# Encoder trunk on one core: the order of the first loads, and a wait in front of the first projection weights

## The diff under test

The first loads are issued in the order x half 0, norm weights, x half 1, tables. The first layer's norm weights are no longer loaded at the head of the layer loop, and the queue no longer waits there for the second x half before it issues the projection weights. The semaphore `gain_free` loses its first increment, and its waits are counted down by one.

```diff
             for t in range(TT):
                 sp.dma_start(x[:, t, :], A["x"].rearrange("b (t p) d -> p (b t) d", p=P)[:, t, :]).then_inc(x_in[t], 16)
                 if t == 0:
-                    sp.dma_start(tab[:, :], A["tables"]).then_inc(tab_in, 16)
+                    sp.dma_start(gain_mix[:, :], A["norm_mix"][0:1, :].broadcast_to((P, D))).then_inc(gain_mix_in, 16)
+            sp.dma_start(tab[:, :], A["tables"]).then_inc(tab_in, 16)
...
             for l in range(DEPTH):
-                sp.wait_ge(gain_free, l * 2 + 1)
-                sp.dma_start(gain_mix[:, :], A["norm_mix"][l:l + 1, :].broadcast_to((P, D))).then_inc(gain_mix_in, 16)
-                if l == 0:
-                    sp.wait_ge(x_in[TT - 1], 16)
+                if l:
+                    sp.wait_ge(gain_free, l * 2)
+                    sp.dma_start(gain_mix[:, :], A["norm_mix"][l:l + 1, :].broadcast_to((P, D))).then_inc(gain_mix_in, 16)
                 for u in range(8):
...
-            sp.wait_ge(gain_free, DEPTH * 2 + 1)
+            sp.wait_ge(gain_free, DEPTH * 2)
             sp.dma_start(gain_mix[:, :], A["norm_final"].unsqueeze(0).broadcast_to((P, D))).then_inc(gain_mix_in, 16)
...
-            dve.sem_inc(gain_free, 1)
             norm_rows(0)
```

## What the kernel has to compute

```python
# SEQ = 256 tokens, D = 1024, 2 layers, float32
for l in range(DEPTH):
    h = rms_norm(x, norm_mix[l])          # x * rsqrt(mean(x^2) + eps) * norm_mix[l]
    proj = h @ w_in[l]                    # 1024 x 4352: q, k, v of two attentions, and gates
    dq, dk, dv, wq, wk, wv, gates = split(proj)
    o_diff = diff_attention(dq, dk, dv, ...)     # 4 heads, T5 bias
    o_win = window_attention(wq, wk, wv, ...)    # 8 heads, T5 bias, sink
    merged = gate_diff * (o_diff @ w_branch_diff[l]) + gate_win * (o_win @ w_branch_win[l])
    x = x + merged @ w_out[l]
    x = x + hier_moe(rms_norm(x, norm_ffn[l]), ...)  # 32 experts, hidden 512, top 2 of a group
out = rms_norm(x, norm_final)
```

## Baseline

| what | value |
|---|---|
| time, median of 3 runs | 1406.31 us (1402.35 to 1406.63) |
| the profiled execution, its time | 1400.52 us |
| the profiled execution, its span | 1398.6 us |
| PE busy | 989.7 us (71%) |
| DVE, ACT, POOL busy | 377.5, 280.3, 93.9 us |
| DMA moved | 473.26 MB, mean 338 GB/s |
| chain that ended last | DMA 45%, PE 31%, SPq 11%, DVE 7%, ACT 4% |

### Its profile

One profiled execution on the slowest core, in us unless ns is written; L12 is line 12 of the kernel. 1 busy time (PEld: TensorE's weight loads), 2 busy tenths in 40 slices (PEclk: granted clock), 3 DMA queues, 4 the chain that ended last, 5 costly groups with the idle time before them and its releaser, 6 DMA issues.

```text
span 1398.6 us, 21084 instructions
## 1 busy us (share of the span) xinstructions
PE 989.7 (71%) x9385; PEld 655.4 (47%) x9385; DVE 377.5 (27%) x743; ACT 280.3 (20%) x664; POOL 93.9 (7%) x58
## 2 busy tenths in 40 slices
PE   6998997765566655565599899885666556656555
PEld 3987855442333333242388776553333333334223
DVE  2566524211111111101236672331111111110111
ACT  2556202110001101011235650220110101101001
POOL 3054100000000000000002530000000000000000
PEclk9999999998888888789799999898988878888987
DMA  9933546999999999999973354489999999999991
GB/s 325 377 129 120 196 176 234 417 424 422 417 424 420 419 421 421 421 422 420 381 268 146 121 185 192 181 348 425 421 417 423 422 419 423 420 419 423 419 418 61
DMA packets 81115, 473.26 MB, mean 338 GB/s; under 512 B 3985, under 2 KB 6126, under 8 KB 64382
## 3 DMA queue, kind: packets, MB, share of 16 engines
q1 hardware_dynamic: 79472, 466.45, 82.3%
q0 software_dynamic: 1456, 5.35, 1.3%
q10 hardware_dynamic: 94, 0.07, 0.0%
HBM read 470.78 MB, written 1.07 MB: 337 GB/s over the span
## 4 chain that ended last, share of the span: by engine, by line
DMA 45%; PE 31%; SPq 11%; DVE 7%; ACT 4%; issue 1%; POOL 0%; DVEq 0%; ACTq 0%
DMA ring<-in_w_exp_up_dram 44%; SPq L445 11%; PE psT L696 8%; PE psA L771 4%; PE psS L780 4%; PE psA L629 2%; PE psA L630 2%; PE psA L631 2%; PE psA L638 2%; ACT h L950 2%; DVE nmx L1200 1%; PE psS L822 1%; DVE h L1189 1%; DVE mx L1193 1%; PE psT L704 1%
## 5 line engine op out<-in xcount | busy, mean ns | idle before, releaser
L696 PE MATMUL psT<-ring,late 128*32 128x256 f32 x1408 | 109.1, 478 | 108.1 <-DMA ring<-in_w_exp_up_dram 108.1
L1428 DVE TENSOR_TENSOR late<-moe,psT 128x128 f32<-128x128 f32 x64 | 18.3, 286 | 540.0 <-ACT moe L1086 540.0
L696 PE MATMUL psT<-ring,hT 128*32 128x256 f32 x1408 | 106.6, 470 | 76.4 <-DMA ring<-in_w_exp_up_dram 75.2
L696 PEld LDWEIGHTS psT<-ring,late 128*32 128x32 f32 x1408 | 59.7, 137 | 156.5 <-issue 144.2
L1086 ACT ACTIVATE moe<-psT 128x128 f32<-128x128 f32 x64 | 17.7, 277 | 539.1 <-PE psT L696 539.1
L631 PE MATMUL psA<-hT_hi_r,ring_r 128*128 128x256 f32 x448 | 125.7, 281 | 0.0
L696 PEld LDWEIGHTS psT<-ring,hT 128*32 128x32 f32 x1408 | 58.8, 135 | 121.7 <-issue 105.8
L1433 DVE COPY hT<-psT 32x256 f32<-32x256 f32 x128 | 54.3, 424 | 165.0 <-PE psT L704 164.2
L704 PE MATMUL psT<-ring,late 128*32 128x256 f32 x1408 | 85.1, 382 | 16.4 <-ACT late L1088 16.4
L582 POOL TENSOR_TENSOR ring_r<-ring,gate_hi_r 128x1024 fp32r<-128x1024 f32 x32 | 76.9, 2412 | 176.0 <-ACT gate_hi_r L1002 176.0
L696 PE MATMUL psT<-late 128*32 128x256 f32 x640 | 48.5, 470 | 53.4 <-DMA late<-in_w_exp_up_dram 53.4
(11 more groups left out here) (209 smaller groups left out, 1361.4 us busy)
## 6 DMA issues: line engine op xcount, KB each, us to landing
ring<-in_w_exp_gate_dram SPq DMA_DIRECT2D x44, 2048.0 KB, 34.4
ring<-in_w_exp_up_dram SPq DMA_DIRECT2D x44, 2048.0 KB, 30.8
ring<-in_w_exp_down_dram SPq DMA_DIRECT2D x44, 2048.0 KB, 34.6
late<-in_w_exp_up_dram SPq DMA_DIRECT2D x21, 2048.0 KB, 30.6
late<-in_w_exp_gate_dram SPq DMA_DIRECT2D x21, 2048.0 KB, 34.1
late<-in_w_exp_down_dram SPq DMA_DIRECT2D x21, 2048.0 KB, 34.4
ring<-in_w_in_dram SPq DMA_DIRECT2D x16, 2048.0 KB, 19.7
ring<-in_w_out_dram SPq DMA_DIRECT2D x4, 2048.0 KB, 7.9
```

The lines of the kernel that those rows point to most:

```text
L696: m = pe.matmul(psT[SLOTS * g:SLOTS * (g + 1), b, 0:2 * P], x_cols(k), gu[:, :, k, g * P:(g + 1) * P], start=(k == 0), stop=(k == KD - 1))
```

## Timing with the edit

The kernel needs nearly the same time, 0.31% more.

The changed kernel is slower: 1407.33 us against 1401.50 us for the kernel before (medians of 22 runs each), ratio 1.0031, 95% interval 1.0021 to 1.0040. By the ratio that is 4.3 us of 1401.5, between 2.9 and 5.6; the two medians alone lie 5.8 us apart, and the text goes by the ratio with its interval. The 1406.31 us that stood ahead of the prediction was the median of three runs of the same kernel before, whose 22 runs lie between 1399.90 and 1406.83 us.

A forecast was written before the change was run, and what follows sets the result against it. The prediction took the kernel to be bound, where the change acts, by the inputs of the first projection product. Both coming sooner start it about 1.9 us earlier: 1406.3 - 1.9 = 1404.4 us, range 1401 to 1407.6 us.

The forecast's parts named there:

- There is a hole to fill: Early loads: DMA moved only 88 GB/s between 9 and 10 us, so weights issued sooner could use that time.
- The weights land at about 15 us: First projection weights: issued near 2.7 us, streaming behind 1.9 MB of x, norm weights and tables, landing at about 15 us.
- The norm weights landed at 11.18 us: First normalization, kernel before: said to have stood until 11.18 us for the norm weights, which were issued last.
- The second half of x lands 1 us later: Early loads: with norm weights ahead of it, the second x half lands about 1 us later than 8.5 us.
- The transposed activations are complete at about 15.4 us: Other input of the first product: squares, root, reciprocal, scaling, transposes and copy after the second x half end at about 15.4 us.
- The strongest way to the other side: Early loads: weight packets share engines, second x half or identity lands 4 us later, time about 1408 us; slower given 0.04.
- The 32 products take what they took: First projection products: an unstated assumption that their time stays as in the kernel before, 13.97 us.
- The lag of the start reaches the end in full: First product to end: expert stream and second layer move with the start, so its shift of about 1.9 us is kept.

## Review

### Why the prediction was wrong

The prediction was 1404.4 us, 1.9 us under the 1406.31 us of three runs, most likely within 0.3%. Measured were 1407.33 us against 1401.50 us, a ratio of 1.0031, so slower. The number lies in the range of 1401 to 1407.6 us only because the base of three runs was 4.8 us high; that is luck. From 1401.5 us the same step gives 1399.6 us and an upper end of 1402.8 us. The direction was wrong.

**The main cause.** The first projection weights landed at 19.71 us instead of 17.21 us although they were issued at 2.63 us instead of 8.48 us. What held them were GpSimd's small constant loads, by the packet records the two of 8 KB and 32 KB that spread one short row over 128 partitions. Their packets stood on a DMA engine for 3.2 us on average (1.4 us in the kernel before) at 7 to 13 us, with the tables and weights queued behind, and eleven of the 16 shares of the weights landed only from 17.82 to 19.71 us. With these loads issued only after the first weights, and the rest of the change as it is, the weights landed at 14.57 us, DMA moved 389 to 410 GB/s from 8 to 12 us instead of 71 to 195, and the time was 0.9994 of the kernel before (0.9980 to 1.0008) instead of 1.0031 (1.0021 to 1.0040).

The page "DMA: Bandwidth & Descriptors" of the Trainium skill, section "Queues, rings and completion order", says that a DMA engine takes its queues in turn and drains a whole packet before it switches. This case's traces agree: in the changed kernel packets of up to 3.51 us on one queue while the core moved 124 and 154 GB/s from 10 to 12 us, and in the kernel before with the small loads moved, packets of 1.50 us on average and 27 GB/s from 22 to 23 us.

**The second cause.** TensorE's lower clock cost 1.55 us: the first 32 products took 15.52 us instead of 13.97 us. TensorE had stood from 8.71 to 14.39 us for the tables and 1.81 us more for the weights, and a product of this shape took up to 1192 ns at first and 592 ns from 22.97 us on; the clock column reads 1.00 all through there, as the record has no entry before 22.97 us. With the old wait put back and the new order kept, the trace shows it outright: 2.81 us of idle time, then a granted clock of 0.50 from 18.5 to 21.8 us, and 15.67 us for the 32 products. With TensorE kept at work ahead of them they took 13.73 us. The page "TensorE: Matmul & The Clock Gate" of the Trainium skill, section "What's actually happening", says that the clock follows how busy the engine has been of late; the traces agree.

Step by step:

- *"There is a hole to fill": the DMA moved 88 GB/s between 9 and 10 us, so earlier weights would use that time.* This step failed, and the forecast with it. The hole had two parts. One was want of queued work, as the prediction had it: in the kernel before the first packet of the weights began at 9.54 us, and with the small loads moved and the wait kept the DMA still moved only 74 GB/s between 8 and 9 us, and with the wait out as well no microsecond from 8 to 12 us was under 389 GB/s. The other part was engines that stood on slow packets, and it was missed. Weights queued early used the time of the free engines, five of the 16, but a load lands with its last engine; the stretch of low throughput grew to five microseconds at 71 to 256 GB/s. The trace of the kernel before had a hint: in the microsecond ahead of the hole, 8 to 9 us, the DMA share was over full, 1.52, at only 246 GB/s.
- *The weights land at about 15 us.* 19.71 us. Without the small loads in the way they landed at 14.57 us, so the count of the bytes ahead of them was right (the 297 KB of small loads, which it left out, are out of the way in that run) and the engines' free time was not.
- *The norm weights landed at 11.18 us.* A small misreading: 11.18 us is how long VectorE had been idle, and the landing was at 11.27 us. Nothing in the sum hangs on it.
- *The second half of x lands 1 us later.* Right, if 0.3 us short: its squares began at 9.89 us instead of 8.57 us.
- *The transposed activations are complete at about 15.4 us.* 18.76 us. The tables, now last of the early loads, landed at 14.27 us, while the sum took only the norm weights and x into account. With the wait kept and the new order, where the tables landed at 11.02 us, the activations were complete at 15.51 us, so the rest of this term was right. The strongest way to the other side that was named, tables or x late behind weight packets and about 1408 us, with a chance of 0.04 for slower, did come about, though the activations were then still 0.95 us ahead of the weights, and what held the tables were small loads rather than the weights.
- *The 32 products take what they took.* This was not said, but the sum needed it. They took 1.55 us more.
- *The lag of the start reaches the end in full.* Right, as far as the runs resolve. It was +4.05 us after the first products, +4.07 us at the branch products, +4.23 us at those of the second layer, and 4.3 us of the time (2.9 to 5.6); a start put 12.52 us later made the time 12.5 us longer (10.1 to 15.0). One run does not fit: with the wait alone taken out the lag was 4.01 us in the trace and at most 3.2 us in the time.

Neither part of the change is harmless alone by the traces. The wait taken out with the old order moved the branch products by 4.01 us, with the norm weights held at 13.1 us as the route. The new order with the wait kept moved them by 2.00 us, of which 0.24 us was the start and 1.70 us the clock: the activations came sooner, the weights did not, and TensorE idled in between. The timed ratios of the two, 1.0010 and 1.0012 with intervals that hold 1, do not tell them from each other nor from no change.

What stays open: why the packets of the small loads take so different times (for the 32 KB load 0.52 and 0.99 us on average with the wait kept, 2.1 to 2.4 us without it, and issued after the first weights 0.28 us in one kernel and 1.50 us in the other), and which of the four loads matters, as all were moved together, a 256 KB broadcast among them. In the stretch from the branch products to the experts the two traces of the changed kernel have 1.5 us more than the one of the kernel before; runs with and without the late start show both values.

### What to carry to other kernels

A stretch of low DMA throughput is room for more work only on the DMA engines that are free in it, and a load lands with its last engine. Look at the packets there: a busy share far over 1 in one slice and few GB/s in the next mean that engines stand on slow packets, and what is queued behind them waits. What took the harm out of the change here was to issue constants that nobody needs yet after the first large load. It gave no measurable gain over the kernel before (0.9994, interval 0.9980 to 1.0008), though the first product came 2.6 us sooner and the branch products 0.75 us. And when one of two inputs is made to come sooner, count what the engine's idle time before the other costs in clock: here 1.7 us in the trace for input that came early and gained nothing, which the time of that run (1.0012, interval 0.9998 to 1.0026) does not tell from nothing.

### What the runs showed of the hardware that was not expected

- A 32 KB load, one short row spread over 128 partitions by GpSimd's queue, took 2.08 us on average and up to 3.51 us for a packet of 2048 bytes in the changed kernel. Issued after the first weights it took 0.28 us on average (1.13 us at most) in the changed kernel and 1.50 us (2.05 us) in the kernel before, where the whole core moved 27 GB/s for a microsecond. The broadcast of 512 KB of norm weights on SyncE's queue showed nothing like it: in the changed kernel it landed 5.0 us after its issue.
- The same gap ahead of the first product cost nothing or 1.5 us, by the clock ahead of it. With the small loads moved on the kernel before, the transposes had brought the clock up, TensorE stood for 1.84 us, and the 32 products took 13.97 us. In the changed kernel the transposes had all run at the low rate (421 ns each, against 273 ns for the last ones there), it stood for 1.81 us, and the products took 15.52 us.
- TensorE's clock rose while it ran nothing but float32 transposes: with the small loads moved on the kernel before, they began at 9.77 us after 1.91 us of idle time, and the trace has full clock from 12.73 us on, where a transpose went from 421 to 273 ns.
